# Attention tiles first in the output projection, and convolution and residuals off GpSimd

## What was changed

The output projection takes its tiles in the order 0 to 7 instead of 4, 5, 0, 1, 2, 3, 6, 7. The probability transposes and the attention's last matmuls move ahead in TensorE's order, the latter ahead of the last projection. The convolution's first tap is a scaled copy on ScalarE, the other two are fused multiply-adds on VectorE. The sample-key copy goes to ScalarE. The residual is no longer scaled and split by itself: the split rows that the projections use already are added, and everything that is added to them (mixed rows, hidden rows, the layer norms' epsilon) is scaled by one over alpha instead. GpSimd loses the convolution, both residual scalings and the key copy.

```diff
-WO_UNITS = ((4, 5), (0, 1), (2, 3), (6, 7))
+WO_UNITS = ((0, 1), (2, 3), (4, 5), (6, 7))
...
 # TensorE
             def residual_rows(L):
 
                 pe.wait_ge(ident_done, 1)
-                pe.wait_ge(res_lo_done, L + 1)
                 for c in range(KT):
                     out = bank[0:OWN, Y_BANKS[L][c // 4], (c % 4) * P:(c % 4 + 1) * P]
-                    nc.tensor.matmul(out, res_hi[:, c, :], ident_r[:, :], start=False, stop=False)
-                    nc.tensor.matmul(out, res_lo[:, c, :], ident_r[:, :], start=False, stop=False)
+                    hi, lo = (x2_hi, x2_lo) if L else (x1_hi[:, :, X1_OWN], x1_lo[:, :, X1_OWN])
+                    nc.tensor.matmul(out, hi[:, c, :], ident_r[:, :], start=False, stop=False)
+                    nc.tensor.matmul(out, lo[:, c, :], ident_r[:, :], start=False, stop=False)
...
             project(6)
+            prob_transposes()
             project(7)
             conv_transposes(1)
-            prob_transposes()
+            attended()
             project(8)
             gate_transposes(0)
-            attended()
 
             for u, tiles in enumerate(WO_UNITS):
                 n = U_WO + u
                 if u == 0:
-                    pe.wait_ge(pt_dve, 1)
-                    pe.wait_ge(gated_lo, 1)
+                    pe.wait_ge(att_lo, 3)
                 if u == 1:
                     gate_transposes(1)
-                    pe.wait_ge(att_lo, 3)
+                if u == 2:
+                    pe.wait_ge(gated_lo, 1)
                 if u == 3:
                     residual_rows(0)
                     pe.wait_ge(gated_lo, 2)
...
 # ScalarE
-            for t, (dst, done) in enumerate(((k_t, k_sum), (v_t, v_sum))):
-                nc.scalar.activation(dst[:, :], kv_s[:, t, 0:T1], ACT.Identity, bias=kv_s[:, t, T1 + 1:T1 + 2]).then_inc(done, 1)
+            nc.scalar.activation(k_t[:, :], kv_s[:, 0, 0:T1], ACT.Identity, bias=kv_s[:, 0, T1 + 1:T1 + 2]).then_inc(k_sum, 1)
+            nc.scalar.activation(kc_all[:, WINDOW:S_KEYS], kv_s[:, 0, KEYS:T1], ACT.Identity, bias=kv_s[:, 0, T1 + 1:T1 + 2]
+                                 ).then_inc(kc_done, 1)
+            nc.scalar.activation(v_t[:, :], kv_s[:, 1, 0:T1], ACT.Identity, bias=kv_s[:, 1, T1 + 1:T1 + 2]).then_inc(v_sum, 1)
...
             weight_hi(U_WI + 6 + AHEAD)
-            conv_input(1)
-            weight_hi(U_BG + AHEAD)
...
-            gate_out(0)
             act.wait_ge(pt_done, 1)
...
+            conv_input(1)
+            weight_hi(U_BG + AHEAD)
+
+            def first_taps(e):
+
+                act.wait_ge(u_done, e + 1)
+                for c in (2 * e, 2 * e + 1):
+                    nc.scalar.activation(conv[:, c, :], u_sb[:, c, 0:U_COLS - 2], ACT.Copy, scale=coef[:, C0 + c:C0 + c + 1]
+                                         ).then_inc(taps_first, 1)
...
+            first_taps(0)
+            gate_out(0)
...
-            gate_out(1)
-            gated_part(0)
             for g in range(N_KV):
                 act.wait_ge(att_done, g + 1)
...
             weight_hi(U_BG + 1 + AHEAD)
+            gate_out(1)
+            first_taps(1)
+            gated_part(0)
             weight_hi(U_WO + AHEAD)
-            residual_high(0)
             weight_hi(U_WO + 1 + AHEAD)
...
-                if m == U_RES:
-                    residual_high(1)
...
 # VectorE
             weight_lo(U_WI + 5 + AHEAD)
-            weight_lo(U_WI + 6 + AHEAD)
             dve.wait_ge(pt_done, 1)
             nc.vector.tensor_copy(p_t[0:OWN_P, 1, :], bank[0:OWN_P, PT_OWN, :]).then_inc(pt_dve, 1)
-            weight_lo(U_BG + AHEAD)
+            weight_lo(U_WI + 6 + AHEAD)
+
+            def convolve(e):
+
+                n = U_COLS - 2
+                for j in (1, 2):
+                    for c in (2 * e, 2 * e + 1):
+                        w = C0 + CT * j + c
+                        dve.wait_ge(taps_first, c + 1) if j == 1 else dve.wait_ge(taps_added, c + 1)
+                        nc.vector.scalar_tensor_tensor(conv[:, c, :], u_sb[:, c, j:j + n], coef[:, w:w + 1], conv[:, c, :],
+                                                       ALU.mult, ALU.add).then_inc(taps_added if j == 1 else conv_done, 1)
...
-            gate(0)
             for g in range(N_KV):
                 dve.wait_ge(att_hi, g + 1)
...
             last.then_inc(att_lo, 1)
+            weight_lo(U_BG + AHEAD)
+            convolve(0)
+            gate(0)
             weight_lo(U_BG + 1 + AHEAD)
             weight_lo(U_WO + AHEAD)
-            residual_low(0)
             weight_lo_half(U_WO + 1 + AHEAD, 0)
+            convolve(1)
             gate(1)
...
-                if m == U_RES:
-                    residual_low(1)
...
 # GpSimd
-            pool.wait_ge(x1_done, 2)
-            nc.gpsimd.tensor_scalar(x_own[:, :, :], x_res[:, :, WINDOW:T1], ALPHA, None, ALU.mult).then_inc(own_done, 1)
-            pool.wait_ge(k_sum, 1)
-            nc.gpsimd.tensor_copy(kc_all[:, WINDOW:S_KEYS], k_t[:, KEYS:T1]).then_inc(kc_done, 1)
...
-            convolve(0)
-            convolve(1)
-            convolve(2)
-            convolve(3)
-
-            pool.wait_ge(x2_dve, KT // 2)
-            pool.wait_ge(res_lo_done, 1)
-            nc.gpsimd.tensor_scalar(x_own[:, :, :], x2_t[:, :, :], 2 * ALPHA, None, ALU.mult).then_inc(own_done, 1)
```

More of the change, by code:

```diff
@@ L119 @@
 U_BG = U_WI + 7
-U_RES = UNITS.index(("U", 2))
 LAST = len(UNITS) - 1
@@ L186, in build @@
         coef = sb("coef", [P, N_COEF])
-        eps = sb("eps", [P, 3])
+        eps = sb("eps", [P, 1])
         warm = sb("warm", [P, 4])
@@ L232, in build @@
         v_tok = sb("v_tok", [P, 3, P], F32)
-        taps = sb("taps", [P, 3, U_COLS - 2], F32)
         conv = sb("conv", [P, CT, U_COLS - 2], F32)
@@ L241, in build @@
         ps_t = sb("ps_t", [P, 2, SR], F32)
-        x_own = sb("x_own", [P, KT, OWN], F32)
         x2_t = sb("x2_t", [P, KT, OWN], F32)
@@ L247, in build @@
         x2_lo = sb("x2_lo", [P, KT, OWN], F32R)
-        res_hi = sb("res_hi", [P, KT, OWN], F32R)
-        res_lo = sb("res_lo", [P, KT, OWN], F32R)
         z_rows = sb("z_rows", [OWN, D_MODEL], F32)
@@ L328, in build @@
         kv_neg_done = sem("kv_neg_done")
-        own_done = sem("own_done")
         late_zero = sem("late_zero")
@@ L345, in build @@
         vt_copied = sem("vt_copied")
-        taps_done = sem("taps_done")
         taps_added = sem("taps_added")
+        taps_first = sem("taps_first")
         conv_done = sem("conv_done")
@@ L366, in build @@
         ident_done = sem("ident_done")
-        res_hi_done = sem("res_hi_done")
-        res_lo_done = sem("res_lo_done")
         y_done = sem("y_done")
@@ L964, in _ @@
             act.wait_ge(var_done, 1)
-            nc.scalar.activation(std[:, :], std[:, :], ACT.Sqrt, bias=eps[:, 2:3]).then_inc(std_done, 1)
+            nc.scalar.activation(std[:, :], std[:, :], ACT.Sqrt, bias=eps[:, 0:1]).then_inc(std_done, 1)
             for i, cs in enumerate(CHUNKS):
@@ L1030, in _ @@
             weight_hi(U_WI + 6 + AHEAD)
-            conv_input(1)
-            weight_hi(U_BG + AHEAD)
-            def gate_out(e):
-                act.wait_ge(u_rows_done, e + 1)
-                rows_out(7 + e, gate_rows, bg_done)
-            gate_out(0)
             act.wait_ge(pt_done, 1)
@@ L1044, in _, with gate_out @@
             nc.scalar.activation(ps_t[0:DEC_SEQ, 1, :], bank[0:DEC_SEQ, PT_S, SR:2 * SR], ACT.Copy).then_inc(pt_act, 1)
-            def residual_high(L):
-                act.wait_ge(own_done, L + 1)
-                nc.scalar.activation(res_hi[:, :, :], x_own[:, :, :], ACT.Copy).then_inc(res_hi_done, 1)
+            conv_input(1)
[5 more added lines that the diff above has]
+                                         ).then_inc(taps_first, 1)
+            def gate_out(e):
+                act.wait_ge(u_rows_done, e + 1)
+                rows_out(7 + e, gate_rows, bg_done)
+            first_taps(0)
+            gate_out(0)
             def gated_part(e):
@@ L1052, in gated_part @@
                 cs = slice(2 * e, 2 * e + 2)
-                nc.scalar.activation(mix_hi[:, CT + 2 * e:CT + 2 * e + 2, :], gate_f32[:, cs, :], ACT.Copy).then_inc(gated_hi, 1)
-            gate_out(1)
-            gated_part(0)
+                nc.scalar.activation(mix_hi[:, CT + 2 * e:CT + 2 * e + 2, :], gate_f32[:, cs, :], ACT.Copy, scale=1 / ALPHA).then_inc(gated_hi, 1)
             for g in range(N_KV):
@@ L1059, in _ @@
                 nc.scalar.activation(mix_hi[group_rows(g), 0:GQA, 0:OWN_P],
-                                     bank[group_rows(g), OUT_BANK[g], 0:GQA * OWN_P].rearrange("p (h q) -> p h q", h=GQA), ACT.Copy
-                                     ).then_inc(att_hi, 1)
+                                     bank[group_rows(g), OUT_BANK[g], 0:GQA * OWN_P].rearrange("p (h q) -> p h q", h=GQA), ACT.Copy,
+                                     scale=1 / ALPHA).then_inc(att_hi, 1)
             act.wait_ge(att_done, 3)
@@ L1066, in _ @@
```

(39 more changed lines are left out.)

## The program it belongs to

```python
def swiglu(x, wg, wu, wd):
    return (jax.nn.silu(x @ wg) * (x @ wu)) @ wd

def short_conv(u, prev, w):
    T = u.shape[1]
    full = jnp.concatenate([prev.astype(u.dtype), u], axis=1)
    out = sum(w[j] * full[:, j:j + T] for j in range(CONV_WIDTH))
    return out, full[:, -(CONV_WIDTH - 1):]

def token_mixer(x, attend, conv_prev, w_in_l, conv_w_l, w_out_l):
    q, k, v, bg, cg, h = project(x, w_in_l)
    a, k_state, v_state = attend(q, k, v)
    c, conv_state = short_conv(cg * h, conv_prev, conv_w_l)
    y = jnp.concatenate([a, bg * c], axis=-1) @ w_out_l
    return y, k_state, v_state, conv_state

def trunk_layer(x, attend, conv_prev, w_in_l, conv_w_l, w_out_l, wg_l, wu_l, wd_l, g_l, b_l):
    x = layer_norm(DN_ALPHA * x + 0.5 * swiglu(x, wg_l[0], wu_l[0], wd_l[0]), g_l[0], b_l[0])
    y, ks, vs, cs = token_mixer(x, attend, conv_prev, w_in_l, conv_w_l, w_out_l)
    x = layer_norm(DN_ALPHA * x + y, g_l[1], b_l[1])
    x = layer_norm(DN_ALPHA * x + 0.5 * swiglu(x, wg_l[1], wu_l[1], wd_l[1]), g_l[2], b_l[2])
    return x, ks, vs, cs
```

## Where the time went without the edit

| | before |
|---|---|
| median of the runs | 334.5 us (334.0 to 334.99) |
| the profiled execution's own time | 333.33 us |
| its span, slowest core (all cores) | 331.4 us (329.6 to 331.4) |
| TensorE matmul busy | 312.2 us (94%) |
| VectorE busy | 255.4 us (77%) |
| ScalarE busy | 217.1 us (66%) |
| GpSimd busy | 34.3 us (10%) |
| weight-unit loads | 77 of 1 MB, median 13.8 us from issue to landing |

### Its profile

The page is one execution under the profiler, slowest core; times in us unless marked ns, Lnnn a source line. Parts: engine busy times, 40 slices in busy tenths (PEclk is TensorE's granted clock), DMA queues, the critical chain, the costliest instruction groups (busy, mean ns, idle before and its releaser), DMA issues.

```text
span 331.4 us, 5428 instructions; the slowest of 8 cores (329.6 to 331.4 us)
## 1 busy us (share of the span) xinstructions
PE 312.2 (94%) x2161; PEld 288.4 (87%) x2161; DVE 255.4 (77%) x332; ACT 217.1 (66%) x327; POOL 34.3 (10%) x41
## 2 busy tenths in 40 slices
PE   6799999999999999999999798799999999999990
PEld 6799999999999999999999696469988888888870
DVE  2678988777777776766879886779999979988824
ACT  4577866655665645654759893858997767777720
POOL 0000000000002000110121259901000000000000
PEclk9599999999999999999999999699999999999996
DMA  7999999998349999986703779592899999998101
GB/s 178 330 336 339 340 316 329 336 347 270 141 130 354 331 343 341 333 277 218 253 2 130 259 264 338 166 323 90 300 316 340 348 335 331 346 337 285 51 0 34
DMA packets 16209, 86.48 MB, mean 261 GB/s; under 512 B 2596, under 2 KB 5100, under 8 KB 6260
## 3 DMA queue, kind: packets, MB, share of 16 engines
q1 hardware_dynamic: 16184, 86.14, 77.5%
HBM read 84.98 MB, written 1.15 MB: 260 GB/s over the span
## 4 chain that ended last, share of the span: by engine, by line
PE 85%; DVE 5%; ACT 3%; issue 2%; DMA 2%; POOL 1%; SPq 1%; DVEq 0%; ACTq 0%
PE banks L523 31%; PE banks L525 14%; PE banks L529 12%; PE banks L530 12%; PE banks L531 12%; DMA x_res<-in_x_t 2%; ACT w_hi L857 1%; DVE w_lo L1140 1%; POOL kc_all L1531 1%; PE banks L614 1%; ACT probs L1017 1%; DVE x_lo L1430 1%; DVE x_t L1437 0%; DVE z_rows L1487 0%; DVE z_rows L1482 0%
## 5 line engine op out<-in xcount | busy, mean ns | idle before, releaser
L1140 DVE TENSOR_TENSOR w_lo<-w_raw,w_hi 128x1024 fp32r<-128x1024 f32 x154 | 182.8, 1219 | 29.2 <-ACT w_hi L857 28.2
L857 ACT ACTIVATE w_hi<-w_raw 128x1024 fp32r<-128x1024 f32 x154 | 156.1, 1051 | 33.4 <-PE banks L525 17.5
L523 PE MATMUL banks<-x_split,w_hi 128*128 128x392 f32 (+1 forms) x368 | 110.3, 370 | 3.3 <-DVE x_split L1198 2.8
L525 PE MATMUL banks<-x_split,w_lo 128*128 128x196 f32 (+1 forms) x368 | 93.9, 255 | 0.0
L523 PEld LDWEIGHTS banks<-x_split,w_hi 128*128 128x128 f32 x368 | 70.4, 191 | 4.5 <-DVE x_split L1198 3.3
L525 PEld LDWEIGHTS banks<-x_split,w_lo 128*128 128x128 f32 x368 | 71.6, 195 | 0.0
L529 PE MATMUL banks<-w_hi,x_hi 128*68 128x256 f32 (+1 forms) x240 | 67.9, 283 | 0.8 <-DVE x_lo L1294 0.4
L531 PE MATMUL banks<-w_hi,x_lo 128*68 128x256 f32 (+1 forms) x240 | 67.2, 280 | 0.0
L530 PE MATMUL banks<-w_lo,x_hi 128*68 128x256 f32 (+1 forms) x240 | 67.1, 280 | 0.0
L523 PE MATMUL banks<-h_hl,w_hi 128*128 128x392 f32 x176 | 51.4, 364 | 0.0
L525 PE MATMUL banks<-h_hl,w_lo 128*128 128x196 f32 x176 | 44.5, 253 | 0.0
(11 more groups left out here) (190 smaller groups left out, 261.7 us busy)
## 6 DMA issues: line engine op xcount, KB each, us to landing
w_raw<-in_weights SPq DMA_DIRECT2D x77, 1024.0 KB, 13.8
w_raw<-in_weights SPq DMA_DIRECT2D x8, 256.0 KB, 6.9
x_res<-in_x_t SPq DMA_DIRECT2D x4, 196.0 KB, 5.6
norm_rows<-in_last_norm SPq DMA_DIRECT2D x1, 544.0 KB
bias_dram<-bias_row SPq DMA_DIRECT2D x1, 512.0 KB
bias<-bias_dram SPq DMA_DIRECT2D x4, 96.0 KB
out_y<-z_rows SPq DMA_DIRECT2D x2, 136.0 KB
out_u<-u_sb SPq DMA_DIRECT2D x1, 144.0 KB
```

The costliest lines, as they stand in the source:

```text
L523: nc.tensor.matmul(out[:, 0:2 * w], part(w_hi, n, at), both, start=start, stop=False)
L525: return nc.tensor.matmul(out[:, 0:w], part(w_lo, n, at), hi, start=False, stop=stop)
L857: nc.scalar.activation(w_hi[:, n % SLOTS, at], raw(n)[:, at], ACT.Copy).then_inc(hi_ready, 1)
L1140: nc.vector.tensor_tensor(w_lo[:, n % SLOTS, at], raw(n)[:, at], w_hi[:, n % SLOTS, at].bitcast(F32), ALU.subtract).then_inc(lo_dve, 1)
```

## A guess before measuring

The prediction took TensorE to bound the kernel around the output projection. Gains of 3.5, 2.1 and 1.6 us, together 7.2, less 0.5 and 2.2, gave 4.5 us and a forecast of 330.0 us, range 327.0 to 333.5.

## Measured

New time over old: 0.9856, so faster.

| | before | after |
|---|---|---|
| median of the runs | 333.95 us (6 runs, 333.82 to 334.99) | 329.19 us (7 runs, 328.97 to 329.86) |
| ratio to before, 95% interval | | 0.9856 (0.9841 to 0.9870) |
| span of the profiled execution, slowest core | 331.4 us | 327.3 us |
| TensorE matmul busy | 312.2 us | 310.9 us |
| VectorE busy | 255.4 us | 256.6 us |

The changed kernel is faster by 1.4%, or 4.8 us.

A forecast was written before the change was run, and what follows sets the result against it.

The forecast's parts named there:

- The 3.5 us wait: TensorE's wait ahead of the first output-projection matmul, put down to issue, stands for GpSimd's convolution; the change gives back 3.5 us.
- It goes because attention tiles come first: First output-projection units use attention tiles, ready while the last gate projection runs, which takes the 3.5 us away.
- The low clock costs 2.1 us more: First output-projection unit ran at a granted clock of 0.57; without the idle stretch about 2.1 of its 5.0 us return.
- The key copy gives back 1.6 us: TensorE waits 1.6 us for GpSimd's copy of the sample keys; as a short ScalarE pass it gives that back.
- Probability transposes wait 0.5 us: Probability transposes, moved ahead of a projection, may wait for ScalarE's scaling; a loss of 0.5 us.
- Gates and splits come 2.2 us late: VectorE, with eight tap passes and 2.3 to 2.4 us per unit's split, delivers gates and splits about 2.2 us late.
- The estimate of the taps: On VectorE the convolution adds eight tap passes at about 0.3 us each.
- Residual work lies off the path: The residual work that is dropped lies mostly off the path that sets the end; no gain counted.
- The weight stream has room: Transfers have room: their share is 0.33 in 223 to 231 us, though 0.99 from 260 us on.

## Afterwards

### Why the prediction was right, and where it was not

**Main cause.** The kernel is 4.8 us faster (333.95 to 329.19 us, ratio 0.9856) because the convolution left GpSimd. TensorE no longer stands 3.5 us ahead of the output projection, and its clock no longer falls to half there. Moving the convolution alone, with the old order of tiles and everything else as before, gave 329.03 us, ratio 0.9846: all of it. With the convolution alone put back on GpSimd in the new order the kernel took 331.48 us: the order covers part of the same wait in another way, so the gains of the two halves overlap and don't add up.

**The forecast** was 330.0 us, 4.5 us less than the 334.5 us it started from, with a range of 327.0 to 333.5 us. The time is inside the range, near its middle. The steps, one by one:

- *The 3.5 us wait, hidden in the profile under "issue", is GpSimd's convolution, and goes.* Right. In the changed kernel no wait stands ahead of the first output-projection unit; with the convolution alone moved it was 0.4 us.
- *It goes because attention tiles come first.* This credited the wrong half. The order does cover the first gate: with the convolution back on GpSimd in that order the 3.5 us stayed away. But then the second gate was late by 2.2 us and the clock fell on three of eight cores, so that only 2.7 us of the gain were left. Once the convolution is off GpSimd the order gains nothing that the time shows: 329.19 us for the whole change, 329.03 us for the convolution alone moved. Only the traced stretch from the first query transpose to the normalised rows is 0.4 to 1.0 us shorter with the whole change.
- *The low clock costs 2.1 us more.* Right, the size perhaps a little high. With 14 matmuls that nobody reads put into the wait, and nothing else changed, the clock stayed at 1.00, near 2.4 GHz, where it had been 0.57, near 1.2 GHz, and the kernel took 1.7 us less (1.2 to 2.3). The page "TensorE: Matmul & The Clock Gate" of the Trainium skill, under "What's actually happening", says that the throttled state is the default and that activity releases it; by that rule unread matmuls must serve as well as useful ones, and here they did.
- *The key copy gives back 1.6 us.* **This is the step that failed.** The length of a wait was taken for what its end would give back. TensorE's wait moved to VectorE's weight split behind the softmax work, 1.6 us as well. With the copy alone put back on GpSimd, TensorE waited 1.7 us for it again, but the traced stretch from the first query transpose to the normalised rows was only 0.3 us longer on the two cores on which the clock held. On the other six the clock fell after the wait, 1.1 us more. The prediction did not see such falls, since it read the slowest core alone, and there the clock had held; in the kernel before it had fallen after this wait on five of eight cores. There the fall did not lengthen the stretch: those five then waited 2.4 to 2.9 us for the convolution instead of 3.5, and their stretch is 43.2 to 43.6 us, against 43.7 to 43.8 on the others. In time, the kernel with the copy alone put back was 0.9 us slower than the changed one (ratio 0.9883 against 0.9856); part of that may be a last output write that took up to 0.8 us longer on four of its cores, for which no run shows a reason. With the convolution alone moved and the copy left on GpSimd, the kernel had the whole gain, so there the copy cost nothing that the time shows.
- *Probability transposes wait 0.5 us.* No wait of TensorE stands ahead of them. That the 1.6 us wait for the weight split, 3 us earlier, gave ScalarE the time is likely, but no run shows it.
- *Gates and splits come 2.2 us late.* Right in kind, too large: only the second gate was late, by 1.1 us, and from 200 us to the end of the output projection TensorE waited for no weight split. With the second gate moved ahead of one half split that wait was gone, the stretch was 0.4 us shorter, and the time was the same (329.08 us). The estimate of the taps was right in size, eight passes of 0.28 us each for 0.3 forecast.
- *Residual work lies off the path.* Nearly. With separate residual rows back the kernel took 329.43 us; TensorE waited 0.6 us longer for the second gate, and part of that was regained behind it.
- *The weight stream has room.* Right: it moved forward by the gain and TensorE stayed busy from 260 to 300 us at a transfer share of 0.98.

In the traced stretch the key copy was counted 1.3 us too high, and the lateness at least 1.1 us and the transposes 0.5 us too high the other way. That these errors nearly cancel, and that the sum came within 0.3 us of the measured gain, is luck. The 3.5 us and the low clock, which carry the result, were read rightly; what takes them away was put down to the wrong half of the change.

**Why the convolution was so slow.** While VectorE ran weight splits almost without pause, from 194 to 204 us, one of GpSimd's tap products took 7.83 us; the same product took 0.46 us while VectorE was idle. The extremes stand in one row of the trace of before (twelve products, ns min/median/max, first and last start):

```profile
L1540 POOL TENSOR_SCALAR taps<-u_sb,coef x12: 461/466/7834, 194.0 to 211.1; 128x70 f32<-128x70 f32 x12
```

The page "SBUF — State Buffer" of the Trainium skill, under "Who interferes with whom", says that a VectorE instruction with two inputs in SBUF contends with a GpSimd instruction that reads SBUF. The splits have two inputs in SBUF, and this trace agrees, with its 7.83 against 0.46 us. No run took the contention away by itself, so the port as its cause is argued and not shown; that the time of the convolution there set the kernel's time is shown.

### What stays open

No run changed the order of tiles and nothing else. With the convolution on GpSimd the new order was tried together with the key copy on ScalarE and without separate residual rows, and the old order with the convolution moved kept the old key copy and residual. So small remainders, a few tenths of a microsecond, are not assigned. From the first transpose of the normalised rows to the end the cores need 105.2 to 106.6 us. The values from 106.5 us on stand on the four even cores of two kernels, the one with the key copy put back on GpSimd and the one with the second gate earlier, and go with a wait of 4.1 us for the last output write. All other cores of all kernels wait 3.2 to 3.6 us. Why the write is longer there stays open.

### What to carry to other kernels

Before you count a wait as a gain, look for what the waiting engine needs next, and when that is ready: here a wait of 1.6 us for the key copy became a wait of 1.6 us for a weight split. When two remedies for one wait come together, ask which one would do alone: moving the slow work off GpSimd gave the whole gain, and reordering around it kept 2.7 of the 4.8 us, as the wait moved to the next consumer. And read every core's clock, not the slowest core's alone: waits of 1.7 and 2.2 us were followed by a low clock that cost another 1.1 and 1.5 us on some of the cores, and the slowest core sets the time.

### What the runs showed of the hardware that was not expected

- A short wait of TensorE was followed by half clock on some cores and not on others, in one and the same execution. After the 1.6 us behind the key copy, in a stretch of small matmuls, it was five of eight cores before and, with the same wait left in, one of eight with the filler matmuls and three of eight with the convolution alone moved; with the copy alone put back (1.7 us) it was six of eight. After a 2.2 us wait for the second gate it was three of eight. After waits of 1.1 us and 1.7 us for the second gate, and after the 1.6 us wait for a weight split, it was none. After the 2.4 to 3.5 us ahead of the output projection in the kernel before it was all eight. In the trace of before, the core shown fell only at the output projection, while others fell twice. A window of one of those, the second a window of the core shown:

```profile
187.60:191.00 3.40, 3.40 (x18) 3.32 (x17) 3.33 (x6) 2.82 (x7) 0.00 (x0) 0.50 0.86 272
```

```profile
188.20:191.60 3.40, 3.40 (x29) 3.17 (x30) 3.33 (x6) 2.52 (x6) 0.00 (x0) 1.00 0.44 142
```

- GpSimd's 128x70 product ranged from 0.46 to 7.83 us in one execution, and to 5.57 us with the convolution on GpSimd in the new order, depending on what VectorE did. VectorE lost far less, but not nothing. From 194 to 204 us its splits took 1.18 to 1.22 us each; beside later GpSimd products and sums, from 208 us on, single ones took up to 1.33 us before and up to 1.36 us with the convolution put back, against 1.22 us in the changed kernel. VectorE's pass for the residual's low part took 0.86 us where it overlapped GpSimd's last sum, and 0.71 us later in the same execution (ns min/median/max):

```profile
L1375 DVE TENSOR_TENSOR res_lo<-x_own,res_hi x2: 706/782/858, 215.6 to 250.5; 128x544 fp32r<-128x544 f32 x2
```
